# Products of zeros on TensorE before the first projections, and another order of the first casts on ScalarE

### Which function is being tuned?

```python
def rms_norm(x, g):
    x32 = x.astype(jnp.float32)
    y = x32 * lax.rsqrt(jnp.mean(x32 * x32, axis=-1, keepdims=True) + EPS)
    return (y * g.astype(jnp.float32)).astype(x.dtype)
...
    for l in range(DEPTH):
        h = rms_norm(x, norm_mix_pre[l])
        mix = hybrid_mixer(h, w_in[l], ...)      # begins with u = h @ w_in
        x = x + rms_norm(mix, norm_mix_post[l])
        h = rms_norm(x, norm_ffn_pre[l])
        x = x + rms_norm(swiglu(h, w_ffn_in[l], w_ffn_out[l]), norm_ffn_post[l])
...
```

### What does the change do?

TensorE gets twelve more products of a zeroed buffer with itself, into a part of PSUM that nothing reads: three of 512 columns before the gain products, three of 128 columns between them and the turning of the first tile, and six of 128 columns between the turning and the first projections. The buffer is float32, zeroed by VectorE at the start. TensorE's wait for the constants, ahead of all of this, stays where it is. On ScalarE the first tile's high part is made before the second half of the first weights is waited for and cast.

```diff
+        def keep_busy(n, w):
+
+            zeros = ikz[:, :, :].rearrange("p a b -> p (a b)")
+            for _ in range(n):
+                T.matmul(ps[:, 6, 0:w], zeros[:, 0:P], zeros[:, 0:w], start=True, stop=True)
+
         if prior is None:
             pe.wait_for(init_ok, 1)
+            keep_busy(3, 512)
             pe.wait_ge(gpost_in, 16)
             for j in range(2):
                 mm = T.matmul(ps[:, 2 + j, :], one_row, gpre1[0:1, 512 * j:512 * j + 512], start=True, stop=True)
             mm.then_inc(first_gain, 1)
+            keep_busy(3, P)
             turn_in(pe.engine, l, 0)
+            keep_busy(6, P)
         lead()
...
             S.copy(high(l, 0)[:, 0:2, :], raw(l, 0)[:, 0:2, :]).then_inc(first_hi, 1)
+            hi_in(act.engine, l, 0)
             act.wait_for(landed[0], 16)
             S.copy(high(l, 0)[:, 2:4, :], raw(l, 0)[:, 2:4, :]).then_inc(hi_ok, 1)
-            hi_in(act.engine, l, 0)
             hi(1)
```

### What does the profiler show before the change?

One profiled execution on the slowest core, in us unless ns is written; L12 is line 12 of the kernel. 1 busy time (PEld: TensorE's weight loads), 2 busy tenths in 40 slices (PEclk: granted clock), 3 DMA queues, 4 the chain that ended last, 5 costly groups with the idle time before them and its releaser, 6 DMA issues. The chain is left out here.

```text
span 2201.6 us, 33754 instructions
## 1 busy us (share of the span) xinstructions
PE 2176.5 (99%) x14480; PEld 1930.8 (88%) x14480; DVE 1459.2 (66%) x1616; ACT 1114.2 (51%) x1423; POOL 44.1 (2%) x46
## 2 busy tenths in 40 slices
PE   8999999999999999999999999999999999999998
PEld 7999998888999999888788888988888888898887
DVE  6778567655768756756677867556648786745664
ACT  5555644544564564545466535444446653544443
POOL 0000000000000000000000000000000010000000
PEclk9999999999999999999999999999999999999999
DMA  8555464655654555556554445446556444445652
GB/s 275 170 153 168 148 203 158 214 195 175 197 182 144 159 171 188 189 184 209 166 178 135 153 135 173 153 154 200 191 159 195 134 154 142 164 153 156 198 191 77
DMA packets 264090, 376.77 MB, mean 171 GB/s; under 512 B 22399, under 2 KB 191429, under 8 KB 263942
## 3 DMA queue, kind: packets, MB, share of 16 engines
q1 hardware_dynamic: 263942, 374.62, 53.1%
HBM read 368.10 MB, written 1.05 MB: 168 GB/s over the span
## 5 line engine op out<-in xcount | busy, mean ns | idle before, releaser
L1365 DVE TENSOR_TENSOR a_wlo<-a_ring,a_whi 128x2048 fp32r<-128x2048 f32 (+1 forms) x173 | 392.9, 2274 | 90.1 <-ACT a_whi L1092 89.6
L3376 DVE TENSOR_TENSOR b_wlo<-b_ring,b_whi 128x2048 fp32r<-128x2048 f32 (+1 forms) x168 | 379.4, 2262 | 105.0 <-ACT b_whi L3040 104.5
L3040 ACT CAST b_whi<-b_ring 128x2048 fp32r<-128x2048 f32 (+1 forms) x168 | 317.9, 1892 | 208.5 <-PE ps L3015 74.8
L1092 ACT CAST a_whi<-a_ring 128x2048 fp32r<-128x2048 f32 (+1 forms) x173 | 328.3, 1899 | 118.3 <-PE ps L972 48.7
L623 PE MATMUL ps<-a_nsp,a_whi 128*128 128x256 f32 x2144 | 387.3, 283 | 0.0
L623 PEld LDWEIGHTS ps<-a_nsp,a_whi 128*128 128x128 f32 x2144 | 334.4, 192 | 0.2
L623 PE MATMUL ps<-a_nsp,a_wlo 128*128 128x256 f32 x1072 | 306.8, 286 | 0.0
L623 PEld LDWEIGHTS ps<-a_nsp,a_wlo 128*128 128x128 f32 x1072 | 205.9, 192 | 1.6 <-issue 1.0
L2456 PE MATMUL ps<-b_whi,b_nsp 128*128 128x512 f32 x512 | 171.4, 400 | 0.0
L633 PE MATMUL ps<-a_nsp,a_whi 128*128 128x512 f32 x576 | 144.5, 393 | 0.0
L633 PEld LDWEIGHTS ps<-a_nsp,a_whi 128*128 128x128 f32 x576 | 103.8, 189 | 18.5
(11 more groups left out here) (596 smaller groups left out, 4277.4 us busy)
## 6 DMA issues: line engine op xcount, KB each, us to landing
a_ring<-in_w_in SPq DMA_DIRECT2D x49, 1024.0 KB, 5.5
b_ring<-in_w_in SPq DMA_DIRECT2D x46, 1024.0 KB, 5.1
a_ring<-in_w_ffn_in SPq DMA_DIRECT2D x44, 1024.0 KB, 5.1
a_ring<-in_w_gate SPq DMA_DIRECT2D x32, 1024.0 KB, 5.7
b_ring<-in_w_up SPq DMA_DIRECT2D x32, 1024.0 KB, 5.4
b_ring<-in_w_down SPq DMA_DIRECT2D x32, 1024.0 KB, 5.0
a_ring<-in_w_ffn_out SPq DMA_DIRECT2D x22, 1024.0 KB, 5.0
a_ring<-in_w_branch SPq DMA_DIRECT2D x16, 1024.0 KB, 5.0
```

Source lines behind the costliest of these rows:

```text
L1092: nc.scalar.copy(high(l, h), raw(l, h)).then_inc(hi_ok, 1)
L1365: nc.vector.tensor_tensor(low(l, h), raw(l, h), high(l, h).bitcast(F32), ALU.subtract).then_inc(lo_ok, 1)
L3040: nc.scalar.copy(high(l, h), raw(l, h)).then_inc(hi_ok, 1)
L3376: nc.vector.tensor_tensor(low(l, h), raw(l, h), high(l, h).bitcast(F32), ALU.subtract).then_inc(lo_ok, 1)
```

### What were the times without the change?

| | before |
|---|---|
| time, median of 3 runs (lowest to highest) | 2204.05 us (2203.96 to 2204.31) |
| the profiled execution's own time | 2203.54 us |
| its span | 2201.6 us |
| TensorE matmul busy | 2176.5 us (99%) |
| VectorE busy | 1459.2 us (66%) |
| ScalarE busy | 1114.2 us (51%) |
| TensorE busy from 0 to 4.5 us | 0.00 us |
| from 4.5 to 8.4 us | 3.78 of 3.90 us |
| from 8.4 to 11.7 us | 1.97 of 3.30 us |
| from 11.7 to 19.7 us | 7.94 of 8.00 us |
| from 19.7 to 22.0 us | 1.34 of 2.30 us |
| from 22.0 to 30.0 us | 8.00 of 8.00 us |

### Did it help?

The kernel needs nearly the same time, 0.14% more.

The changed kernel took 2206.97 us (median of 22 runs, 2206.29 to 2208.21) where the kernel before took 2204.17 us (22 runs, 2201.88 to 2205.17). The ratio is 1.0014, with a 95% interval of 1.0008 to 1.0021: slower by 2.8 us. The profiled execution took 2208.14 us, so it is one of the longer ones, and its span of 2206.1 us is 4.5 us longer than the profiled span before, whose execution (2203.54 us) was one of the shorter ones.

The account below looks back on a forecast made before the run. TensorE, busy 99% of the span, was taken as the bound. A gain 3.1 us late, less what faster projections keep of 2.4 us after waits, summed to 2.3 us, up to 1.4 us more: 2206.6 us, range 2204.4 to 2208.8 us.

Parts of the forecast that it names:

- The zeros begin at the constants, not at the memsets: At TensorE's start: the products of zeros sit behind the unchanged wait for the constants, so they begin at 4.5 us.
- Three cost about 5.2 us, less once the rate rises; the gain ends at 11.4 us: Ahead of the gain: three float32 products of 512 columns make 5.2 us; VectorE's first scaling begins 3.1 us late.
- The fast rate comes at about 9 us and the projections then run fast: First projections: TensorE, busy from 4.5 us, speeds up; 12 or so slow matmuls save 0.2 us each, 2.4 us.
- Most of the 2.4 us saved in the projections is lost to the new order on ScalarE: Second weights: a 1.05 us cast now precedes ScalarE's 1.90 us and VectorE's 2.29 us; low parts come at 19.4 us.
- The sum, 2.3 us and up to 1.4 us more if the rate rises late: Second tile's turning: matmuls before it end at 22.2 us, against its start at 19.93 us before; 2.3 us lost.
- Nothing later gives it back: After the second tile's turning: no later part of the kernel recovers the 2.3 us, or up to 1.4 us more.

### Why was the prediction right?

**The main cause is the three wide products of zeros, of 512 columns each, because they run between the arrival of the constants and the gain row that TensorE spreads over 128 partitions, for which VectorE's first scaling and all behind it wait.** With them alone added to the kernel before it took 2207.47 us against 2204.3 (ratio 1.0015); with them alone taken out of the changed kernel it took 2204.54 us (ratio 1.0001); moved to TensorE's idle time ahead of the constants they cost nothing (2204.29 us). The changed kernel took 2206.97 and 2207.92 us in two series. The other parts of the change count only beside them: with all products of zeros and the old order on ScalarE it took 2205.37 us, 2.1 us less than with the three alone and 1.6 us less than with the whole change, and its ratio to the kernel before (1.0005, from 0.9997 to 1.0014) is not clear of noise.

- *The zeros begin at the constants, not at the memsets: right.* TensorE's wait for the constants precedes them, and they began at 4.52 us, as the two products that spread the gain had at 4.54.
- *Three cost about 5.2 us, less once the rate rises; the gain ends at 11.4 us: right.* They held TensorE for 5.36 us in one execution of the changed kernel and 4.54 us in another. Their weight loads came every 0.85 us, two for each product, so 1.7 us a product at the slow rate, as for the gain products. VectorE's first scaling, which waits for the gain, began at 11.83 and 11.19 us, against 8.35 before. The Trainium skill's "FP8 and Floating Point Precision", section "TensorE Precision Notes", gives true float32 four passes through the array; the trace agrees, with 1.7 us against 0.43 us for a product of the same columns in the projections.
- *The fast rate comes at about 9 us and the projections then run fast: right.* In one execution the weight loads of the zeros went from 0.34 to 0.19 us at 8.22 us; in the other the last one, at 8.10 us, still took 0.34 us. The gain products took 1.98 us instead of 3.78, and pairs of projection matmuls 0.62 us instead of 1.05. The Trainium skill's "TensorE: Matmul & The Clock Gate", section "What's actually happening", says that "the default state is throttled, and activity releases the throttle"; the trace agrees about the rise.
- *Most of the 2.4 us saved in the projections is lost to the new order on ScalarE, which casts the first tile's high part ahead of the second half of the first weights: the loss was right in size, the order's share of it mis-sized.* Where the rate held, the scaling was 2.8 us late and the turning of the second tile, its eight transposes, 2.0 us, so 0.8 us came back and 1.6 us did not. The turning began at 21.92 us with the new order and 21.30 us with the old, so the order costs 0.6 us of that at the start. The rest is lost in either order: the high and low parts of the weights are made on ScalarE and VectorE, whose operations took as long at either rate (1.9 and 2.29 us for the second weights). Before the change TensorE began on the second weights at 17.0 us and their low part had been ready at 15.86, so a faster TensorE could gain about 1.1 us there. With the old order it already waited 0.53 us for that part, with the new one 1.22 us.
- *The sum, 2.3 us and up to 1.4 us more if the rate rises late: right in size, and the extra came in another way.* The low parts of the second weights, which the forecast put 8.0 us behind the gain, were ready 7.8 us behind the first scaling's start where the rate held and 8.3 us where it fell. The start lost 2.0 us where the rate held and 3.1 us where it fell to 1.2 GHz again, from 13.0 to 16.4 us. It fell after the gain products, which use one row, three products of zeros of 128 columns and the first transposes. The same work stood there where it held, so this order of work does not explain the fall; its cause stays open.
- *Nothing later gives it back: right, but something was added for which the forecast had no term.* In the first profiled execution of the change the delay was 3.0 us at 1655 us and 4.5 us at the end. In the second it was 1.7 us at 1654 us and 3.2 us at the end. Between lies a late fall of the clock (granted 0.79 over 1656 to 1664 us in both), which thus makes up 1.5 us of each. TensorE had waited twice for a norm there, 1.0 us each time, but it waited as long in the kernel before, where the clock held. Since the sum had only the start, the closeness of the forecast 2206.6 us to the measured 2206.97 us is in part luck. Of eight profiled executions four show the late fall: both of the changed kernel, the one with the wide products alone, and the one with them ahead of the constants. The kernel before, the two without the wide products, and the one with all products of zeros and the old order do not. Whether the shift of the start brings it or it comes by chance was not tried and stays open. In its profile the kernel with the early zeros was 1.4 us ahead at 1651 us and 0.1 us behind at the end, so this fall took back what the start had won.

### What carries over to other kernels?

Work that only keeps TensorE busy was free in time in which TensorE waited anyway, and held up everything behind it once it stood behind the wait that releases the critical chain (in the changed kernel 4.5 to 5.4 us of zeros put the gain off by 2.8 to 3.5 us): look at which wait stands ahead of it in the program, not at where its operands are ready. Price it by its type, since a float32 product of 512 columns took four times as long here as one of the projections. And before buying a faster rate, look at how long ahead the other engines are: their slack of about 1 us was the most that TensorE could gain here before it waited for them.

### What did the runs show of the hardware that was not expected?

- The rate can fall again soon after it has risen, while TensorE still has work: it was busy for all of 13.0 to 16.4 us, and the granted clock read 0.51 there. Four weight loads of the first tile's transposes took 0.42 us just before and the next four 0.71 us (the rows below). With the wide zeros alone the clock read 0.53 from 13 to 20 us. In another execution of the same changed kernel it read 1.00 over the first stretch.
- The moment of the first rise differs between executions of nearly the same start: pairs of projection matmuls still took 1.05 us at 15.31 us in the kernel before, and already 0.63 us at 15.28 us with only ScalarE's order changed. The granted clock read 1.00 during that first slow stretch, so only the durations show it.
- In the execution of the change with the drop at 13 us the six products of zeros of 128 columns behind the turning took 2.58 us instead of 1.50, and the first projections began at 16.54 us instead of 14.48: products meant to hold the rate became one more thing to wait for when it was lost. Yet with all products of zeros and the old order the rate held at the start, where it fell with the wide ones alone. One profile of each cannot say how often they hold it.

```profile
12.63 0.42 PEld L569 LDWEIGHTS ps<-con,a_probs 128*128 128x128 f32 x4 [0.17 <-DVE a_probs L550]
...
13.29 0.71 PEld L569 LDWEIGHTS ps<-con,a_probs 128*128 128x128 f32 x4 [0.24 <-DVE a_probs L550]
```
